# Attention pair ends of a hybrid decoder kernel: bank copies, logarithms and the first value product at other steps

## The chip, the cores and the metric

The kernel runs on the eight cores of one Trainium2 chip, two sequences of 2048 tokens to a core, with no traffic between cores. The metric is the device time in microseconds of the slowest core.

## What is computed

One decoder layer over x of 16 x 2048 x 1024: an attention branch with a low-rank key and value (MLA, 8 heads), a gated linear attention branch (GLA, 4 heads), a merge of both, and a per-layer embedding gate. The change touches only the MLA branch:

```python
cq = rmsnorm(cq, q_norm_g);  q = (cq @ w_uq).reshape(b, s, 8, 64 + 32)
ckv = rmsnorm(ckv, kv_norm_g);  kv = (ckv @ w_ukv).reshape(b, s, 8, 64 + 64)
k_rope = rope(kr, positions);  q_rope = rope(q_rope, positions)
sc = (q_nope . k_nope + q_rope . k_rope) * 96 ** -0.5   # causal
pr = softmax(sc);  o_mla = pr @ v
y_a = (o_mla * silu(gate_mla)) @ w_mla_br
```

## The kernel before

**Passes.** Each core runs three passes one behind the other: M (attention, about 80 to 680 us of the span), G (GLA) and P (merge, output projection, embedding gate). Each engine has its own program, written out in order; engines wait for each other only at semaphores.

**Attention.** Pass M takes the core's 4096 tokens in eight blocks b of 512 queries; blocks 0 to 3 are the first sequence, 4 to 7 the second. A block has four head pairs i, and a pair has `nk(b)` = 4, 8, 12 or 16 steps j, one for each tile of 128 keys; the last four are on the diagonal, with ever fewer query columns (512, 384, 256, 128) and a mask matmul (L397). f counts the steps of the whole pass. In a step TensorE computes the scores of two heads (`scores(f)`, L394) into banks 0 and 1 or 2 and 3 by turns, ScalarE exponentiates both (`weights(f)`, L613) into one of three buffers pT, and TensorE multiplies with the values two steps later (`outputs(f - 2)`, L412). Scores f need the bank that exponential f - 2 frees. The value product of a pair accumulates in bank 4 for one head and bank 5 for the other. V carries 64 columns of ones, so half of each bank is the numerator and the other half the softmax denominator.

**Pair end.** When all value products of a pair are done, `pair_end` has a part on three engines. ScalarE takes the logarithm of both denominators out of the banks into dn (L602, L603) and then exp(-x) of it (L605). VectorE copies the two numerator halves out of the banks into oc (L709, L710). GpSimd multiplies dn by the SiLU gate sg (L512), then oc by dn into ua (L517), and issues its store (L519). The parts stand in the next pair: on ScalarE and VectorE behind step 1, on GpSimd ahead of step 2's units. The next pair's first value product (at step 2) waits with `hold` until both logarithms and both copies are done. The next pair end waits for ua_done.

**Filler.** Between the steps TensorE also prepares block b + 1: `prepare` gives out the units of `UNITS` (T transposes of the normalised tokens, L and K low-rank projections, S sums of squares, G gate, Q queries, R rotary keys, X rotary queries, N keys, V values) by a budget: a unit has a cost in `SHARE`, and every step but a block's last two gets an equal part of the total of 199. `ended(b)` says in which step a unit ends, and ScalarE, VectorE and GpSimd do their part of it (`after`) behind that step. Filler matmuls use banks 6 and 7 by turns. What the prediction names of this: in blocks 1 and 5 the last gate unit ends in the second pair's step 2, and ScalarE then does a sine (L565), and the SiLU of the whole gate (L596), with a table load ahead of the sine and one behind the SiLU; unit R ends in the third pair's step 3, VectorE multiplies it (L686 to L689) and copies (L692), GpSimd rotates it (L500, L501), and VectorE's products of unit X (L696), which free its bank for the first N unit (L364), wait for that rotation. In block 7 there is no filler; banks 6 and 7 are idle.

**After the pass.** ScalarE's first work in pass G (L982) empties the bank that TensorE needs for its second value projection (L837).

Of the kernel before, what the change touches and what calls it, by code (L numbers as in the profile page):

```python
# [36 lines left out]
def _program(known):  # L37
# [48 lines left out]
    with top:  # L86
# [55 lines left out]
        def pass_M(wreg, g_early):  # L142
# [60 lines left out]
            with contextlib.ExitStack() as st_:  # L203
# [28 lines left out]
                st = sb(st_, "stM", [128, 12], F32)  # L232
                powc = sb(st_, "powcM", [128, 2], F32)
# [20 lines left out]
                def score_bank(f):  # L254
                    return 2 * (f % 2)

# [27 lines left out]
                def tensor(pe):  # L284
# [115 lines left out]
                    def outputs(f):  # L400
# [8 lines left out]
                        for hh in range(2):  # L409
                            if j == 0:  # L410
                                hold(4 + hh, den_ln.at(b, i, hh), o_cp.at(b, i, hh))
                            ins = pe.matmul(ps[4 + hh][:, c0:512], lhsT=V[:, T, i, hh:hh + 2, :].rearrange("p a d -> p (a d)"), rhs=pT[f % 3][:, hh, c0:512],  # L412
                                            start=j == 0, stop=j == nk(b) - 1)
# [69 lines left out]
                def gpsimd(pool):  # L483
# [26 lines left out]
                    def pair_end(b, i):  # L510
# [6 lines left out]
                        pool.tensor_tensor(out=ua[:, i, :], in0=oc[:], in1=dn[:], op=ALU.mult).then_inc(*ua_done.mark(b, i))  # L517
                        pool.wait_ge(*ua_done.at(b, i))
# [16 lines left out]
                    for b in range(8):  # L535
# [6 lines left out]
                        for k, (i, j) in enumerate(steps(b)):  # L542
                            if i and j == 2:
                                pair_end(b, i - 1)
                            if b and (i, j) == (0, 2):
# [6 lines left out]
                def scalar(act):  # L552
# [54 lines left out]
                    def weights(f):  # L607
# [3 lines left out]
                        if f >= 3:  # L611
                            act.wait_ge(*pv.at(f - 3))
                        act.activation(out=pT[f % 3][:, :, c0:512], in_=big[:, score_bank(f):score_bank(f) + 2, c0:512], func=AF.Exp,  # L613
# [1149 lines left out]
```

## Time and profile before

| | us |
|---|---|
| median of the two timed runs | 1571.37 (1571.04 and 1571.7) |
| the profiled execution, its own time | 1575.16 |
| its span on the slowest core (core 6) | 1573.6 |
| spans of the eight cores | 1561.6 to 1573.6 |
| mean granted TensorE clock of core 6 | 0.962 of full speed |

The rows below are of core 6. Times are from the start of the span; the profiled execution's time is 1.6 us longer than its span, and 3.8 us longer than the median. A timeline row gives the start, the duration, engine, line, operation, out<-in and how many instructions it stands for; in brackets is the idle time ahead of it and what ended it. Matmul ends are modelled, and a row's duration includes the way through the array: full matmuls of 512 columns that follow each other start 0.216 us apart. Some matmul records are missing.

### The profile page before, as it was taken

Reading aid. Unit: us, or ns where it says so; the run is one execution under the profiler, and the core shown is the slowest. Engines: PE = TensorE matmul, PEld = TensorE weight load, DVE = VectorE, ACT = ScalarE, POOL = GpSimd, SP = SyncE. Lnnn points to the kernel's source line nnn. Section 1 sums busy time; section 2 is a strip of 40 time slices with the busy share of each in tenths; the row PEclk is TensorE's granted clock in tenths of the full one; section 3 lists DMA queues with packets and bytes.
Section 4 is the critical chain, followed back from the end, with each engine's and each line's share of the span. In section 5 each row is a group of like instructions: output and inputs, shape, how many; then the busy total and the mean of one; then the engine's idle time right before and its main releaser. Section 6 shows DMA issues by size and latency. Waiting matters only on the chain.

```text
span 1573.6 us, 25442 instructions; the slowest of 8 cores (1561.6 to 1573.6 us)
## 1 busy us (share of the span) xinstructions
PE 1378.6 (88%) x7101; PEld 647.6 (41%) x7240; DVE 841.6 (53%) x1170; ACT 830.0 (53%) x1185; POOL 427.5 (27%) x570
## 2 busy tenths in 40 slices
PE   3687797889777888899999989999999999999994
PEld 1233343434333433344444444444444444444442
DVE  5766655544765633035655554455555555555555
ACT  2265677778556678965455542343434444443443
POOL 2114222302242213221111112233333333333322
PEclk9789999999999999999999999999999999999997
DMA  9632212111320106169711104313131324231311
GB/s 179 123 119 65 68 55 64 58 58 28 91 68 8 54 7 116 28 125 182 166 46 42 43 26 130 106 58 111 57 111 58 111 59 126 64 117 58 94 36 54
DMA packets 45828, 124.71 MB, mean 79 GB/s; under 512 B 5743, under 2 KB 21376, under 8 KB 42624
## 3 DMA queue, kind: packets, MB, share of 16 engines
q1 hardware_dynamic: 27872, 98.98, 20.7%
q0 software_dynamic: 17824, 24.10, 9.8%
q8 instruction: 67, 1.10, 0.3%
q14 instruction: 65, 0.53, 0.1%
HBM read 105.08 MB, written 35.78 MB: 90 GB/s over the span
## 4 chain that ended last, share of the span: by engine, by line
PE 71%; issue 8%; DVE 7%; ACT 7%; DMA 3%; POOL 2%; DVEq 0%; ACTq 0%; SPq 0%; POOLq 0%; another core or an unknown queue 0%
PE ps L1226 14%; PE ps L1233 7%; PE ps L1348 7%; PE ps L394 7%; PE ps L412 7%; PE ps L1374 6%; PE ps L304 6%; PE ps L839 6%; PE ps L837 2%; DMA wreg<-w_kr 2%; PE ps L1365 2%; ACT pT L613 1%; PE ps L352 1%; PE ps L875 1%; PE ps L1356 1%
## 5 line engine op out<-in xcount | busy, mean ns | idle before, releaser
L613 ACT ACTIVATE pT<-ps 128x1024 bf16<-128x1024 f32 (+1 forms) x320 | 279.5, 892 | 127.9 <-PE ps L397 60.1
L394 PE MATMUL ps<-qT,kT 96*128 96x512 bf16 (+3 forms) x640 | 188.0, 363 | 24.8 <-ACT pT L613 22.6
L412 PE MATMUL ps<-pT,V 128*128 128x512 bf16 (+3 forms) x613 | 175.3, 360 | 24.8 <-ACT dn L602 12.3
L304 PE MATMUL ps<-hT,wreg 128*128 128x512 bf16 (+1 forms) x622 | 164.2, 399 | 18.5 <-DVE hT L663 8.3
L512 POOL TENSOR_TENSOR dn<-dn,sg 128x512 f32<-128x512 f32 x32 | 38.6, 1206 | 317.0 <-ACT dn L605 300.4
L1226 PE MATMUL ps<-hu,wP 128*128 128x512 bf16 x502 | 120.9, 381 | 2.2 <-issue 1.7
L839 PE MATMUL ps<-hTG,wreg 128*128 128x512 bf16 x496 | 117.7, 379 | 4.3 <-DVE qt L1056 3.4
L1226 PE MATMUL ps<-wreg,wP 128*128 128x512 bf16 x494 | 118.9, 379 | 0.9
L1374 PE MATMUL ps<-wpg,x1nT 128*128 128x512 bf16 x502 | 115.0, 379 | 3.4 <-ACT x1nT L1524 2.8
L1252 ACT ACTIVATE sa<-ps 128x512 bf16<-128x512 f32 x112 | 66.3, 592 | 91.7 <-DVE t L1259 52.1
L394 PEld LDWEIGHTS ps<-qT,kT 96*128 96x128 bf16 x640 | 64.5, 101 | 103.4 <-issue 60.9
L304 PEld LDWEIGHTS ps<-hT,wreg 128*128 128x128 bf16 (+1 forms) x640 | 64.4, 103 | 94.4 <-issue 37.3
L412 PEld LDWEIGHTS ps<-pT,V 128*128 128x128 bf16 x640 | 59.3, 101 | 85.1 <-issue 45.0
L1456 POOL TENSOR_TENSOR stP<-stP,powc 128x1 f32<-128x1 f32 x64 | 32.5, 508 | 222.9 <-ACT junkP L1538 205.2
L1531 ACT ACTIVATE sig<-ps,stP 128x1024 f32<-128x1024 f32 x32 | 35.6, 1114 | 108.2 <-PE ps L1374 108.2
L1259 DVE TENSOR_TENSOR t<-ps,sa 128x512 bf16<-128x512 f32 x112 | 74.4, 685 | 29.5 <-PE ps L1233 27.9
L1599 DVE SCALAR_TENSOR_TENSOR et<-ps,stP,gple_bc 128x1024 f32<-128x1024 f32 x32 | 41.1, 1284 | 80.6 <-POOL stP L1458 80.6
L1374 PEld LDWEIGHTS ps<-wpg,x1nT 128*128 128x128 bf16 x512 | 50.0, 98 | 63.1 <-issue 3.1
L1538 ACT ACTIVATE junkP<-xtP 128x1024 bf16<-128x1024 f32 x28 | 29.6, 1057 | 86.1 <-DVE xtP L1609 86.1
L1226 PEld LDWEIGHTS ps<-wreg,wP 128*128 128x128 bf16 x512 | 50.1, 98 | 60.4 <-issue 0.2
L1226 PEld LDWEIGHTS ps<-hu,wP 128*128 128x128 bf16 x512 | 49.5, 98 | 61.4 <-issue 3.1
L671 DVE COPY low<-ps 128x512 f32<-128x512 f32 x72 | 49.2, 688 | 47.7 <-PE ps L304 45.9
(191 smaller groups left out, 2496.2 us busy)
## 6 DMA issues: line engine op xcount, KB each, us to landing
xtP<-x SPq DMA_DIRECT2D x28, 512.0 KB, 4.7
out<-xtP SPq DMA_DIRECT2D x28, 512.0 KB, 3.0
xt<-x SPq DMA_DIRECT2D x16, 512.0 KB, 3.5
hTG<-x SPq DMA_DIRECT2D x16, 512.0 KB, 4.9
hu<-hT SPq DMA_DIRECT2D x8, 1024.0 KB, 4.4
hTG<-hu SPq DMA_DIRECT2D x8, 1024.0 KB, 7.2
hu<-hu SPq DMA_DIRECT2D x4, 2048.0 KB, 11.8
wreg<-hu SPq DMA_DIRECT2D x4, 2048.0 KB, 12.2
```

The costliest lines, as they stand in the source:

```text
L304: ins = pe.matmul(ps[o][0:width, :], lhsT=w[:, k, col:col + width], rhs=hT[:, k, :], start=k == 0, stop=k == 7)
L394: ins = pe.matmul(ps[o][:, c0:512], lhsT=kT[0:96, 2 * i + hh, T * 128:(T + 1) * 128], rhs=qT[b % 2][0:96, 2 * i + hh, c0:512], start=True, ...
L412: ins = pe.matmul(ps[4 + hh][:, c0:512], lhsT=V[:, T, i, hh:hh + 2, :].rearrange("p a d -> p (a d)"), rhs=pT[f % 3][:, hh, c0:512], start= ...
L613: act.activation(out=pT[f % 3][:, :, c0:512], in_=big[:, score_bank(f):score_bank(f) + 2, c0:512], func=AF.Exp, scale=SCALE).then_inc(*pro ...
L671: dve.tensor_copy(out=low[:, low_slot(u), :], in_=ps[bank[b, u]][:]).then_inc(*proj_cp.mark(b, *u))
L839: ins = pe.matmul(ps[o][:], lhsT=wG[:, k, col:col + 128], rhs=hT[:, k, :], start=k == 0, stop=k == 7)
L1226: ins = pe.matmul(ps[b][:], lhsT=wP[:, k, w * 1024 + m * 128:w * 1024 + (m + 1) * 128], rhs=hus[g % 2][:, k, :], start=k == 0, stop=k == 7)
L1233: ins = pe.matmul(ps[b][:], lhsT=(wml, wgl_)[w][:, c, m * 128:(m + 1) * 128], rhs=hus[g % 2][:, 8 + 4 * w + c, :], start=c == 0, stop=c == 3)
L1252: act.activation(out=gate_at(g, m, w), in_=ps[bank["mrg", g, m, w]][:], func=AF.Sigmoid).then_inc(*gated.mark(g, m, w))
L1259: dve.tensor_tensor(out=prod_at(g, m, w), in0=ps[bank["y", g, m, w]][:], in1=gate_at(g, m, w), op=ALU.mult).then_inc(*prod.mark(g, m, w))
L1348: ins = pe.matmul(ps[b + half][:], lhsT=mgs[g % 2][:, m, cs], rhs=wo[:, m, half * 512:(half + 1) * 512], start=m == 0, stop=m == 7)
L1374: ins = pe.matmul(ps[pg_bank(n) + half][:], lhsT=x1nT[n % 2][:, c, :], rhs=wpg[:, c, half * 512:(half + 1) * 512], start=c == 0, stop=c == 7)
```

## The change

The pair end is changed on every engine:

- VectorE copies both whole banks, numerators and denominators, into an oc of twice the size (two copies as before, 128 partitions instead of 64), at the same step as before.
- ScalarE takes the logarithms from that copy, behind step 2 instead of step 1, and waits for each copy.
- GpSimd does its part ahead of step 3's units instead of step 2's, and multiplies oc by dn in two products of 64 partitions each.
- TensorE makes no value product at step 2 of a pair and two at step 3; the first waits only for the copies. So pT has four buffers instead of three.
- In block 7 the pairs 0 and 2 accumulate in banks 6 and 7, pairs 1 and 3 in 4 and 5.
- The statistics tiles st and powc lie in a free part of cst; oc and pT grow.

```diff
-                pT = [sb(st_, "pT%d" % i, [128, 2, 512], BF16) for i in range(3)]
+                pT = [sb(st_, "pT%d" % i, [128, 2, 512], BF16) for i in range(4)]
-                oc = sb(st_, "oc", [128, 512], F32)
+                oc = sb(st_, "oc", [128, 2, 512], F32)
...
+                def out_bank(b, i):
+
+                    return 6 if b == 7 and i % 2 == 0 else 4
...
                         for hh in range(2):
+                            o = out_bank(b, i) + hh
                             if j == 0:
-                                hold(4 + hh, den_ln.at(b, i, hh), o_cp.at(b, i, hh))
+                                hold(o, o_cp.at(b, i, hh))
...
                             scores(f)
-                            if f >= 2:
+                            if f >= 2 and j == 3:
+                                outputs(f - 3)
+                            if f >= 2 and j != 2:
                                 outputs(f - 2)
...
-                        pool.tensor_tensor(out=ua[:, i, :], in0=oc[:], in1=dn[:], op=ALU.mult).then_inc(*ua_done.mark(b, i))
+                        for hh in range(2):
+                            rows = slice(64 * hh, 64 * hh + 64)
+                            pool.tensor_tensor(out=ua[rows, i, :], in0=oc[rows, hh, :], in1=dn[rows, :], op=ALU.mult).then_inc(*ua_done.mark(b, i, hh))
...
-                            if i and j == 2:
+                            if i and j == 3:
                                 pair_end(b, i - 1)
...
                     def pair_end(b, i):
-                        act.wait_ge(*pv.at(at_step[b, i, nk(b) - 1]))
                         if pair_before(b, i):
-                            act.wait_ge(*ua_done.at(*pair_before(b, i)))
-                        act.activation(out=dn[0:64, :], in_=ps[4][64:128, :], func=AF.Ln).then_inc(*den_ln.mark(b, i, 0))
-                        act.activation(out=dn[64:128, :], in_=ps[5][0:64, :], func=AF.Ln).then_inc(*den_ln.mark(b, i, 1))
+                            act.wait_ge(*ua_done.at(*pair_before(b, i), 1))
+                        act.wait_ge(*o_cp.at(b, i, 0))
+                        act.activation(out=dn[0:64, :], in_=oc[64:128, 0, :], func=AF.Ln).then_inc(*den_ln.mark(b, i, 0))
+                        act.wait_ge(*o_cp.at(b, i, 1))
+                        act.activation(out=dn[64:128, :], in_=oc[0:64, 1, :], func=AF.Ln).then_inc(*den_ln.mark(b, i, 1))
...
-                        if f >= 3:
-                            act.wait_ge(*pv.at(f - 3))
+                        if f >= 4:
+                            act.wait_ge(*pv.at(f - 4))
...
-                            if i and j == 1:
+                            if i and j == 2:
                                 pair_end(b, i - 1)
...
-                        dve.tensor_copy(out=oc[0:64, :], in_=ps[4][0:64, :]).then_inc(*o_cp.mark(b, i, 0))
-                        dve.tensor_copy(out=oc[64:128, :], in_=ps[5][64:128, :]).then_inc(*o_cp.mark(b, i, 1))
+                        for hh in range(2):
+                            dve.tensor_copy(out=oc[:, hh, :], in_=ps[out_bank(b, i) + hh][:]).then_inc(*o_cp.mark(b, i, hh))
```

The end of a block's fourth pair moves in the same way, from steps 1 and 2 of the next block's first pair to steps 2 and 3.

On ScalarE, block 5, steps 0 and following of its second pair, before (L613 exponentials of the scores, L602 to L605 the pair end, L565 the sine, L596 the SiLU):

```order
L613 ACTIVATE pT1_32<-ps 128x1024
L613 ACTIVATE pT2_33<-ps 128x1024
L602 ACTIVATE dn_37<-ps 64x512
L603 ACTIVATE dn_37<-ps 64x512
L605 ACTIVATE dn_37<-dn_37 128x512
L613 ACTIVATE pT0_31<-ps 128x1024
L565 ACTIVATE cs_28<-cs_28 128x1024
L596 ACTIVATE sg0_34<-low_22 128x2048
L613 ACTIVATE pT1_32<-ps 128x1024
L613 ACTIVATE pT2_33<-ps 128x1024
```

The same place after (L622 exponentials, L610 to L614 the pair end, L573 the sine, L604 the SiLU):

```order
L622 ACTIVATE pT0_31<-ps 128x1024
L622 ACTIVATE pT1_32<-ps 128x1024
L622 ACTIVATE pT2_33<-ps 128x1024
L610 ACTIVATE dn_38<-oc_37 64x512
L612 ACTIVATE dn_38<-oc_37 64x512
L614 ACTIVATE dn_38<-dn_38 128x512
L573 ACTIVATE cs_28<-cs_28 128x1024
L604 ACTIVATE sg0_35<-low_22 128x2048
L622 ACTIVATE pT3_34<-ps 128x1024
L622 ACTIVATE pT0_31<-ps 128x1024
```

The pair end has moved behind the third exponential and so stands directly ahead of the sine; the number of instructions is the same.

On GpSimd, block 5, the end of the second pair and the key rotation of the next block, before (L512, L517 and L519 the pair end, L500 and L501 the rotation):

```order
L512 TENSOR_TENSOR dn<-dn,sg_35 128x512
L517 TENSOR_TENSOR ua<-oc,dn 128x512
L519 DMA hu<-ua 128x512
L500 TENSOR_TENSOR kr<-low 16x512
L501 TENSOR_TENSOR kr<-low 16x512
```

The same place after (L518, L525 and L527 the pair end, L506 and L507 the rotation):

```order
L518 TENSOR_TENSOR dn<-dn,sg_36 128x512
L525 TENSOR_TENSOR ua<-oc,dn 64x512 x2
L527 DMA hu<-ua 128x512
L506 TENSOR_TENSOR kr<-low 16x512
L507 TENSOR_TENSOR kr<-low 16x512
```

The order is the same here, with one product more; what moves is ScalarE's exponential that it waits for. In blocks 0 and 4 the rotation of the queries (L507 and L508 before) now stands ahead of the second pair's end instead of behind it.

On TensorE, block 5, from step 2 of its third pair, before (L394 scores, L412 value products, L304 filler of unit R, L352 of unit X):

```order
L394 MATMUL ps<-qT1_21,kT_11 128x512 x2
L412 MATMUL ps<-pT0_31,V_12 128x512 x2
L304 MATMUL ps<-hT_19,wreg_6 80x512 x2
L394 MATMUL ps<-qT1_21,kT_11 128x512 x2
L412 MATMUL ps<-pT1_32,V_12 128x512 x2
L352 MATMUL ps<-cqn_25,wreg_6 128x512 x2
```

The same place after (L397 scores, L416 value products, L307 and L355 filler):

```order
L397 MATMUL ps<-qT1_21,kT_11 128x512 x2
L307 MATMUL ps<-hT_19,wreg_6 80x512 x2
L397 MATMUL ps<-qT1_21,kT_11 128x512 x2
L416 MATMUL ps<-pT0_31,V_12 128x512 x2
L416 MATMUL ps<-pT1_32,V_12 128x512 x2
L355 MATMUL ps<-cqn_25,wreg_6 128x512 x2
```

Step 2 has no value product, and step 3 has two.

## Rows read from the trace of the kernel before

**Rows 1.** The page: busy time of TensorE, then the chain by engine.

```profile
PE 1378.6 (88%) x7101; PEld 647.6 (41%) x7240; DVE 841.6 (53%) x1170; ACT 830.0 (53%) x1185; POOL 427.5 (27%) x570
...
PE 71%; issue 8%; DVE 7%; ACT 7%; DMA 3%; POOL 2%; DVEq 0%; ACTq 0%; SPq 0%; POOLq 0%; another core or an unknown queue 0%
```

**Rows 2.** Waits to 780 us: us in total, times, longest.

```profile
PE ps L412 <- ACT dn L602: 12.3, 12, 1.3
...
PE ps L412 <- ACT dn L603: 8.3, 15, 1.7
```

**Rows 3.** Timeline of ScalarE, block 7 between two pair ends.

```profile
613.89 12.59 ACT L613 ACTIVATE pT<-ps 128x1024 bf16<-128x1024 f32 x14
626.86 1.94 ACT L613 ACTIVATE pT<-ps 128x1024 bf16<-128x1024 f32 x2 [0.37 <-PE ps L394]
```

**Rows 4.** Groups by form to 780 us: count, busy us, mean ns, idle before.

```profile
L671 DVE COPY low<-ps 128x512 f32<-128x512 f32 x72 | 49.2, 688 | 47.7 <-PE ps L304 45.9 <-remote 1.2 <-DVE cs L653 0.2
...
L710 DVE COPY oc<-ps 64x512 f32<-64x512 f32 x32 | 22.2, 695 | 1.0
...
L605 ACT ACTIVATE dn<-dn 128x512 f32<-128x512 f32 x32 | 20.1, 630 | 2.9
...
L500 POOL TENSOR_TENSOR kr<-low 16x512 bf16<-16x512 f32 x8 | 10.1, 1257 | 49.2 <-DVE low L689 49.2
```

**Rows 5.** Timeline of all engines, block 6, end of the second pair.

```profile
581.17 0.59 ACT L602 ACTIVATE dn<-ps 64x512 f32<-64x512 f32 x1
...
582.63 0.38 PE L412 MATMUL ps<-pT,V 128*128 128x512 bf16 x1 [1.66 <-ACT dn L603]
...
583.01 1.92 ACT L613 ACTIVATE pT<-ps 128x1024 bf16<-128x1024 f32 x2
...
584.60 1.27 POOL L517 TENSOR_TENSOR ua<-oc,dn 128x512 bf16<-128x512 f32 x1 [0.20 <-POOL dn L512]
...
585.44 0.60 PE L394 MATMUL ps<-qT,kT 96*128 96x512 bf16 x2
```

**Rows 6.** Timeline of all engines, block 5, end of the second pair.

```profile
508.75 1.26 POOL L500 TENSOR_TENSOR kr<-low 16x512 bf16<-16x512 f32 x1
...
510.08 1.26 POOL L501 TENSOR_TENSOR kr<-low 16x512 bf16<-16x512 f32 x1
...
511.45 2.49 DVE L696 TENSOR_TENSOR low<-ps,cs 128x512 f32<-128x512 f32 x4 [2.49 <-POOL kr L501]
...
512.88 0.38 PE L364 MATMUL ps<-ckvn,wreg 128*128 128x512 bf16 x1 [1.32 <-DVE low L696]
```

**Rows 7.** Timeline of all engines, block 3, end of the first pair.

```profile
330.09 0.38 PE L412 MATMUL ps<-pT,V 128*128 128x512 bf16 x1 [1.35 <-DVE oc L709]
```

**Rows 8.** Timeline of all engines, block 5, end of the first pair.

```profile
483.81 0.59 ACT L602 ACTIVATE dn<-ps 64x512 f32<-64x512 f32 x1
...
484.71 0.60 PE L394 MATMUL ps<-qT,kT 96*128 96x512 bf16 x2
...
485.64 1.01 ACT L613 ACTIVATE pT<-ps 128x1024 bf16<-128x1024 f32 x1
...
486.67 1.28 ACT L565 ACT_TABLE_LOAD   x1
...
493.30 0.48 PE L394 MATMUL ps<-qT,kT 96*128 96x384 bf16 x1 [2.58 <-ACT pT L613]
```

**Rows 9.** Timeline of VectorE, block 4, end of the third pair.

```profile
448.69 0.68 DVE L709 COPY oc<-ps 64x512 f32<-64x512 f32 x1
```

**Rows 10.** Timeline of all engines, the end of the attention pass.

```profile
679.02 0.69 DVE L710 COPY oc<-ps 64x512 f32<-64x512 f32 x1
...
680.17 1.08 ACT L982 ACTIVATE soft<-ps 128x512 f32<-128x512 f32 x2
```

**Rows 11.** Busy times by stretch; the granted clock stands behind POOL.

```profile
493.40:499.20 5.80, 5.80 (x22) 2.77 (x22) 1.38 (x2) 2.08 (x3) 0.00 (x0) 0.50 0.00 0
...
509.10:512.80 3.70, 2.46 (x15) 1.27 (x15) 1.35 (x3) 1.41 (x2) 2.17 (x2) 1.00 0.42 79
```

More of the change, by code:

```diff
@@ L226, in pass_M @@
                 qr = sb(st_, "qr", [128, 2, 512], BF16)
[L227 removed]
+                pT = [sb(st_, "pT%d" % i, [128, 2, 512], BF16) for i in range(4)]
                 sg = [sb(st_, "sg%d" % i, [128, 4, 512], BF16) for i in range(2)]
[L229 removed]
+                oc = sb(st_, "oc", [128, 2, 512], F32)
                 dn = sb(st_, "dn", [128, 512], F32)
                 ua = sb(st_, "ua", [128, 4, 512], BF16)
[L232 to L233 removed]
+                st, powc = cst[:, 64:76], cst[:, 76:78]
                 w_at = {n: signal("M_in_" + n) for n in ("wMl", "wMk", "wMb", "wkr", "wuq", "wkk", "wkv", "gin")}
@@ L409, in outputs @@
                         for hh in range(2):
+                            o = out_bank(b, i) + hh
                             if j == 0:
-                                hold(4 + hh, den_ln.at(b, i, hh), o_cp.at(b, i, hh))
-                            ins = pe.matmul(ps[4 + hh][:, c0:512], lhsT=V[:, T, i, hh:hh + 2, :].rearrange("p a d -> p (a d)"), rhs=pT[f % 3][:, hh, c0:512],
+                                hold(o, o_cp.at(b, i, hh))
+                            ins = pe.matmul(ps[o][:, c0:512], lhsT=V[:, T, i, hh:hh + 2, :].rearrange("p a d -> p (a d)"), rhs=pT[f % 4][:, hh, c0:512],
                                             start=j == 0, stop=j == nk(b) - 1)
@@ L516, in pair_end @@
                             pool.wait_ge(*u_out[i].at(b - 1))
-                        pool.tensor_tensor(out=ua[:, i, :], in0=oc[:], in1=dn[:], op=ALU.mult).then_inc(*ua_done.mark(b, i))
-                        pool.wait_ge(*ua_done.at(b, i))
+                        for hh in range(2):
+                            rows = slice(64 * hh, 64 * hh + 64)
+                            pool.tensor_tensor(out=ua[rows, i, :], in0=oc[rows, hh, :], in1=dn[rows, :], op=ALU.mult).then_inc(*ua_done.mark(b, i, hh))
+                        pool.wait_ge(*ua_done.at(b, i, 1))
                         pool.dma_start(out=hu[b, :, 8 + i, :], in_=ua[:, i, :]).then_inc(*u_out[i].mark(b, by=16))
@@ L542, in gpsimd @@
                         for k, (i, j) in enumerate(steps(b)):
-                            if i and j == 2:
+                            if i and j == 3:
                                 pair_end(b, i - 1)
-                            if b and (i, j) == (0, 2):
+                            if b and (i, j) == (0, 3):
                                 pair_end(b - 1, 3)
@@ L610, in weights @@
                         act.wait_ge(*score.at(f))
-                        if f >= 3:
-                            act.wait_ge(*pv.at(f - 3))
-                        act.activation(out=pT[f % 3][:, :, c0:512], in_=big[:, score_bank(f):score_bank(f) + 2, c0:512], func=AF.Exp,
+                        if f >= 4:
+                            act.wait_ge(*pv.at(f - 4))
+                        act.activation(out=pT[f % 4][:, :, c0:512], in_=big[:, score_bank(f):score_bank(f) + 2, c0:512], func=AF.Exp,
                                        scale=SCALE).then_inc(*prob.mark(f))
@@ L623, in scalar @@
                             weights(at_step[b, i, j])
-                            if i and j == 1:
+                            if i and j == 2:
                                 pair_end(b, i - 1)
-                            if b and (i, j) == (0, 1):
+                            if b and (i, j) == (0, 2):
                                 pair_end(b - 1, 3)
@@ L707, in pair_end @@
                         if pair_before(b, i):
-                            dve.wait_ge(*ua_done.at(*pair_before(b, i)))
-                        dve.tensor_copy(out=oc[0:64, :], in_=ps[4][0:64, :]).then_inc(*o_cp.mark(b, i, 0))
-                        dve.tensor_copy(out=oc[64:128, :], in_=ps[5][64:128, :]).then_inc(*o_cp.mark(b, i, 1))
+                            dve.wait_ge(*ua_done.at(*pair_before(b, i), 1))
+                        for hh in range(2):
+                            dve.tensor_copy(out=oc[:, hh, :], in_=ps[out_bank(b, i) + hh][:]).then_inc(*o_cp.mark(b, i, hh))
                     dve.memset(V[:, :, :, 1, :], 1.0).then_inc(*v_ones.mark(0))
```

## The prediction, as it was put on record

> **What bounds the kernel now.** I read the page's busy shares and chain first, then the waits, then the groups of the attention pass, then its timelines. The reader is to see that TensorE is the engine to save on: busy 1378.6 us of 1573.6, with 71% of the chain that ended last [rows 1]. The change touches the attention pass alone, about 80 to 680 us. The waits say what a pair end costs TensorE there: 12.3 us behind the first logarithm and 8.3 behind the second [rows 2]. Some 21 us is therefore all that can be won at these places, and a part of it is in the last block, where ScalarE sets the pace: behind a pair end it does 14 and then 2 exponentials with 0.37 us of idle time between them, and then the next pair end [rows 3]. Elsewhere the question is what the other engines do meanwhile for the next block's preparation, since TensorE waits for that too, in order.
>
> **The change part by part.** Prices first. A bank copy took 695 ns for 64 partitions and 688 for 128; the exponential of 128x512 out of SBUF 630 [rows 4], a logarithm out of the bank 0.59 us [rows 5]. So whole banks cost VectorE nothing more. A logarithm out of SBUF is in no row; between 0.59 and 0.63 it costs 0 to 0.1 us a pair end, and I take 0.1 as part of the sums below. GpSimd's product in two halves: 16x512 took 1257 ns [rows 4], 128x512 1.27 us [rows 5], so fewer partitions save nothing, and two products start 1.33 us apart [rows 6]. I take +1.3 us of GpSimd a pair end; the other end is 0, if half the partitions took half the time.
>
> *What is won.* Take the end of block 6's second pair [rows 5]. TensorE stood 1.66 us behind logarithms that begin at 581.17 (0.22 of it is a product without a record). ScalarE's chain Ln, Ln, Exp took from there to 583.01, 1.84 us. In the new order the third exponential comes first and the chain behind it, and TensorE goes on until the scores of step 5, which need the bank that the fourth exponential frees; that one now stands behind the chain. Third exponential 581.15, chain 582.05, fourth 583.9 to 584.8, its bank released at 585.07 (0.25 later, as between the logarithm's end at 582.38 and the product at 582.63). Up to these scores both orders issue the same matmuls, so the gain is 585.44 - 585.07 = 0.37 us of the 1.4. With F us of filler in a step and T = 0.87 + F for the whole step, step 6's scores start 1.7 + F + 3T behind the chain's old begin before and 3.9 + T after, so the gain is about 3F - 0.44: nothing at F = 0.15, 0.2 at 0.22, 0.5 at 0.32, and the whole stall only above F = 0.6. The filler that a step holds follows from the unit costs: 4.33 of 199 a step in blocks 2 and 6, which is 1.44 matmuls of unit R (0.31 us) at the second end and 0.96 of unit N (0.21) at the third; 6.6 in blocks 1 and 5, 1.5 matmuls (0.32) and more towards unit V at the third. I take 0.6 for the third pair end of blocks 1 and 5, 0.15 for blocks 2 and 6, 0.2 for block 3. At block 3's first end the filler is 1.1 us, and the wait of 1.35 for a copy [rows 7] goes: +1.6 with the second copy's. The first ends of blocks 2 and 6 win nothing, since the next filler unit's bank waits for VectorE, which is behind anyway. Won: 1.2 + 0.3 + 0.2 + 1.6 = 3.3 us. Block 7: 0; the 1.84 us stay on ScalarE and change places, and the other banks end a wait behind which ScalarE is the late one.
>
> *First loss: the SiLU place, blocks 1 and 5, first pair end* [rows 8]. ScalarE did the chain from 483.81, in a time when it would have been idle, one exponential at 485.64, and from 486.67 table load, sine, SiLU, table load and two exponentials without a gap, for which TensorE waits 2.58 us until 493.30. Now the exponential comes first: its scores (484.71, two of 0.216) reach ScalarE at 485.47. The chain starts 1.03 behind it at 486.5 and the table load 1.84 later at 488.35, not 486.67: 1.7 us later, with all that follows. TensorE's wait becomes 4.2. Twice: -3.4.
>
> *Second loss: the key rotation, blocks 1 and 5, second pair end* [rows 6]. GpSimd does the pair end and right behind it, in both orders, the rotation, at 508.75 and 510.08; VectorE's L696 waited 2.49 us for it, and TensorE 1.32 for L696. The pair end now starts one exponential later (+1.0) and is one product longer (+1.3), so L696 starts at 513.8, not 511.45, and TensorE's filler at 515.2, not 512.88. What TensorE wins ahead of it only lengthens the wait, to some 6 us. Twice: -4.6.
>
> *Smaller.* Blocks 2 and 6, the same place: GpSimd is free 0.3 later than needed, -0.6 for both. Blocks 0 and 4: at the first end no wait for a logarithm, +0.4. At the third, the copy of 448.69 [rows 9] needs ua_done of the second: GpSimd now does the query rotation first (until 445.2, two of 1.27), then 1.15 and two products to 449.1; the copy starts at 449.2, and the V copies behind it, for which TensorE waits, 0.5 later than before, so all of the 0.4 and 0.5 more is lost; -1.0 for both blocks. Start of block 4: the logarithm for the sum of squares now stands directly behind the chain and starts 0.3 later, and VectorE and TensorE wait for it: -0.3. End of the pass: the logarithms wait for copies of which the second starts at 679.02 and lasts 0.69; ScalarE's first work for the next pass moves from 680.17 to 681.05 [rows 10], and TensorE, which needs that bank at once, with it: -0.9.
>
> *Sum at an unchanged clock*: 3.3 - 3.4 - 4.6 - 0.6 - 1.0 - 0.3 - 0.9 = -7.5, slower.
>
> *Clock.* Behind the wait of 2.58 us the granted clock was 0.50 (1.2 GHz) for 5.8 us; behind one of 1.4 us at 509.1 it was 1.00 (2.4 GHz) [rows 11]. The wait of near 6 us will have the low level behind it, twice; bounds 0 and 2.9 us each (half of 5.8). I take 1.5 each, since other low stretches may go with shorter stalls: -3.0. Total 10.5 us slower.
>
> The Trainium skill (TensorE: Matmul & The Clock Gate, Part 1) says that sustained activity releases the throttle and idleness brings it back. By that rule the two long waits cost more than their length; the trace agrees with a granted clock of 0.50 behind the wait of 2.58 us.
>
> The profiled execution took 1575.2 us, 3.8 above the median of 1571.4 of the two timed runs. It becomes 1575.2 + 10.5 = 1585.7, the median 1581.9.
>
> **The rivals.**
> A, *the stalls are worth their whole length*. If TensorE had enough filler to reach step 5's scores only after the fourth exponential, the 13 stalls of 1.3 us in blocks 1 to 6 would be saved (16.3 instead of 3.3): 13.0 better, 1568.9, not slower. It decides where F is over 0.6 us at most pair ends. For it: the waits name the logarithms as what TensorE stands behind. Against: the filler there is one or two matmuls a step (0.22 to 0.43 us).
> B, *GpSimd's halves run side by side*, as they touch other partitions. Then 1.3 us less at the rotation in blocks 1, 5, 2 and 6 (0.3 in the last two) and no late ua_done in 0 and 4: 2.6 + 0.6 + 1.0 = 4.2 better, 1577.7. Against: the two products of the rotation touch other partitions too, with nothing between them, and started 1.33 us apart with 1.26 each [rows 6].
> The Trainium skill (GPSIMD Engine Reference, 2.1 Instruction dispatch) says that a core of GpSimd starts the next instruction as soon as its own share of the last is done; that would be rival B, and rows 6 speak against it.
> C, *the low clock spreads*: behind each of six lengthened waits (blocks 0, 1, 2, 4, 5, 6) 2.9 us and not 3.0 in all: 14.4 worse at most, some 10 likely, 1592.
> D, *the units absorb the shifts*, because a later wait of TensorE was as long: then all that moves is 0 to 3 us, 1572.
>
> **How the numbers follow.** Forecast 0.55, A 0.17, B 0.08, C 0.10, D 0.10. The range goes from 1567, below A, to 1592, C. A measurement of this kernel tells 2% (31 us) from no change, and no case comes near it: faster 0.01, same 0.96, slower 0.03.
>
> **What would show it.** In the new profile: TensorE's wait for an exponential behind the SiLU 4.2 us in blocks 1 and 5; a wait of TensorE for L696's successor of near 6 us in these blocks, with a granted clock near 0.5 behind it; value products that no longer wait for logarithms, and score matmuls that wait more for exponentials; an attention pass some 9 us longer and the later passes as long as before. The forecast is wrong if the SiLU place's wait stays at 2.6, if L696's successor starts no later against the scores of its pair, or if the attention pass ends earlier than at 680.

## The result and the profile after

The kernel after took 1584.36 us (median; before 1572.03 beside it). The ratio of the two is 1.0071, 95% interval 1.0058 to 1.0084: 9 to 13 us slower, and no difference by a bound of 2%. Forecast were 10.5 us slower, 1581.9.

The profiled execution spans 1580.0 us on its slowest core, 2. The page, TensorE's busy time and the chain that ended last, as in [rows 1]:

```profile
PE 1384.9 (88%) x7240; PEld 647.7 (41%) x7240; DVE 838.3 (53%) x1170; ACT 830.4 (53%) x1185; POOL 468.9 (30%) x602
...
PE 69%; issue 8%; DVE 8%; ACT 7%; POOL 3%; DMA 3%; DVEq 0%; ACTq 0%; SPq 0%; POOLq 0%
```

GpSimd has 41 us more work, as much as the second product makes (32 times 1.3). All that follows is of core 6, whose rows stand in groups 2 to 11. Its groups by form (the mean of one in ns stands before the second bar, then the idle time before):

```profile
L416 PE MATMUL ps<-pT,V 128*128 128x512 bf16 x425 | 129.3, 389 | 1.7 <-issue 0.4 <-DVE oc L719 0.2
...
L525 POOL TENSOR_TENSOR ua<-oc,dn 64x512 bf16<-64x512 f32 x64 | 85.3, 1333 | 9.0 <-POOL dn L518 6.0
...
L719 DVE COPY oc<-ps 128x512 f32<-128x512 f32 x64 | 41.2, 685 | 68.2 <-PE ps L416 66.7 <-DVE cs L662 1.0
...
L610 ACT ACTIVATE dn<-oc 64x512 f32<-64x512 f32 x32 | 20.1, 627 | 2.5 <-DVE oc L719 1.8
```

The change did what it says: value products (L416) wait for next to nothing any more (0.2 us, for copies), where [rows 2] had 20.6 us for logarithms. The waits of TensorE show where that went:

```profile
PE ps L397 <- ACT pT L622: 42.6, 32, 5.0
PE ps L367 <- DVE low L705: 20.6, 8, 5.8
```

The scores (L397) wait 42.6 us for exponentials, 22.6 before, and the key projection behind the rotation (L367) 20.6 us for L705, where the same line waited 7.5 before. First the rotation's place, block 5, end of the second pair; the rows answer to [rows 6]:

```profile
505.15 1.14 POOL L518 TENSOR_TENSOR dn<-dn,sg 128x512 f32<-128x512 f32 x1 [13.94 <-ACT dn L614]
...
506.49 2.60 POOL L525 TENSOR_TENSOR ua<-oc,dn 64x512 bf16<-64x512 f32 x2 [0.20 <-POOL dn L518]
509.63 0.58 POOL L527 DMA_DIRECT2D hu<-ua  x1 [0.54 <-POOL ua L525]
510.28 1.25 POOL L506 TENSOR_TENSOR kr<-low 16x512 bf16<-16x512 f32 x1
511.61 1.25 POOL L507 TENSOR_TENSOR kr<-low 16x512 bf16<-16x512 f32 x1
512.96 2.48 DVE L705 TENSOR_TENSOR low<-ps,cs 128x512 f32<-128x512 f32 x4 [6.95 <-POOL kr L507]
514.40 0.58 PE L367 MATMUL ps<-ckvn,wreg 128*128 128x512 bf16 x1 [5.79 <-DVE low L705]
```

The rotation stands behind the whole pair end. VectorE is idle for 6.95 us, and TensorE for 5.79. The granted clock (the third number from the end) ahead of that wait and behind it:

```profile
506.10:508.60 2.50, 2.45 (x15) 1.30 (x15) 0.00 (x0) 1.79 (x3) 2.22 (x3) 1.00 0.03 7
514.40:519.00 4.60, 4.38 (x15) 2.14 (x17) 2.71 (x5) 1.41 (x2) 2.48 (x2) 0.51 0.29 57
```

Then the SiLU place, end of the first pair of block 5, against [rows 8]:

```profile
482.91 1.02 ACT L622 ACTIVATE pT<-ps 128x1024 bf16<-128x1024 f32 x1 [1.68 <-PE ps L397]
483.96 0.63 ACT L610 ACTIVATE dn<-oc 64x512 f32<-64x512 f32 x1
484.61 0.63 ACT L612 ACTIVATE dn<-oc 64x512 f32<-64x512 f32 x1
485.33 0.63 ACT L614 ACTIVATE dn<-dn 128x512 f32<-128x512 f32 x1
485.98 1.28 ACT L573 ACT_TABLE_LOAD   x1
...
492.61 0.48 PE L397 MATMUL ps<-qT,kT 96*128 96x384 bf16 x1 [4.99 <-ACT pT L622]
```

The chain stands directly ahead of the table load, as foretold, and TensorE waits 4.99 us (before 2.58). From table load to TensorE's next scores it is 6.63 us in both kernels: nothing behind the load changed.

To see where the loss lies I took the starts of the 320 exponentials of weights in both traces, on every core, and for each block the time from its first exponential to that of the next block (the last block: to its last), after minus before. Medians of eight cores, in us; a block holds the end of the fourth pair of the block ahead, and the forecasts are the prediction's terms put in their blocks, the clock with them:

| block | forecast | measured |
|---|---|---|
| 0 | +0.5 | +0.6 |
| 1 | +4.9 | +6.0 |
| 2 | +0.15 | +0.2 |
| 3 | -1.8 | -2.3 |
| 4 | +0.8 | +0.4 |
| 5 | +4.9 | +6.8 |
| 6 | +0.15 | +0.1 |
| 7 | 0 | -3.3 on five cores, -0.7 on three |
| end of the pass | +0.9 | +0.9 on all eight |

They sum to 9.4 us (block 7 as on the five cores), the forecasts to 10.5. Medians hide that the cores differ: block 0 by -0.9 to +2.9, block 4 by +0.3 to +3.5. From the first exponential to L991 the pass is 8.2 to 16.6 us longer by core, 11.6 in the median. The passes behind it are as long as before within 0.3 us on five cores; on cores 4, 5 and 6 they are 3.1 to 3.2 us shorter. The picture by block is two blocks that lose, one that wins, and a win in block 7 that was not forecast.

### The profile page after: what moved, and what is told of

It is laid out like the page before. It is cut to its first block, busy times and chain, and to the rows that moved or that the text cites. A ratio compares the mean times of both kernels' runs of the same rounds, so it can differ in the third digit from the quotient of the medians.

```text
span 1580.0 us, 25582 instructions; the slowest of 8 cores (1572.4 to 1580.0 us)
## 1 busy us (share of the span) xinstructions
PE 1384.9 (88%) x7240; PEld 647.7 (41%) x7240; DVE 838.3 (53%) x1170; ACT 830.4 (53%) x1185; POOL 468.9 (30%) x602
## 4 chain that ended last, share of the span: by engine, by line
PE 69%; issue 8%; DVE 8%; ACT 7%; POOL 3%; DMA 3%; DVEq 0%; ACTq 0%; SPq 0%; POOLq 0%
PE ps L1235 14%; PE ps L1242 7%; PE ps L1357 7%; PE ps L1383 6%; PE ps L397 6%; PE ps L416 6%; PE ps L848 6%; PE ps L307 5%; PE ps L846 2%; ACT pT L622 2%; DMA wreg<-w_kr 2%; PE ps L1374 2%; DVE oc L719 1%; PE ps L355 1%; PE ps L884 1%
## 5 line engine op out<-in xcount | busy, mean ns | idle before, releaser
L622 ACT ACTIVATE pT<-ps 128x1024 bf16<-128x1024 f32 (+1 forms) x320 | 277.9, 891 | 131.7 <-PE ps L400 72.4
L397 PE MATMUL ps<-qT,kT 96*128 96x512 bf16 (+3 forms) x640 | 186.6, 361 | 43.3 <-ACT pT L622 42.6
L307 PE MATMUL ps<-hT,wreg 128*128 128x512 bf16 (+1 forms) x640 | 166.1, 396 | 22.8 <-DVE hT L672 9.8
L416 PE MATMUL ps<-pT,V 128*128 128x512 bf16 (+3 forms) x640 | 173.4, 361 | 0.4 <-DVE oc L719 0.2
L518 POOL TENSOR_TENSOR dn<-dn,sg 128x512 f32<-128x512 f32 x32 | 37.8, 1182 | 287.6 <-ACT dn L614 287.6
L397 PEld LDWEIGHTS ps<-qT,kT 96*128 96x128 bf16 x640 | 65.0, 102 | 129.7 <-issue 90.1
L307 PEld LDWEIGHTS ps<-hT,wreg 128*128 128x128 bf16 (+1 forms) x640 | 63.7, 103 | 99.3 <-issue 41.0
L525 POOL TENSOR_TENSOR ua<-oc,dn 64x512 bf16<-64x512 f32 x64 | 85.3, 1333 | 9.0 <-POOL dn L518 6.0
L416 PEld LDWEIGHTS ps<-pT,V 128*128 128x128 bf16 x640 | 59.3, 101 | 52.5 <-issue 9.0
L719 DVE COPY oc<-ps 128x512 f32<-128x512 f32 x64 | 41.2, 685 | 68.2 <-PE ps L416 66.7
```

The lines of the kernel that those rows point to most:

```text
L307: ins = pe.matmul(ps[o][0:width, :], lhsT=w[:, k, col:col + width], rhs=hT[:, k, :], start=k == 0, stop=k == 7)
L397: ins = pe.matmul(ps[o][:, c0:512], lhsT=kT[0:96, 2 * i + hh, T * 128:(T + 1) * 128], rhs=qT[b % 2][0:96, 2 * i + hh, c0:512], start=True, ...
L416: ins = pe.matmul(ps[o][:, c0:512], lhsT=V[:, T, i, hh:hh + 2, :].rearrange("p a d -> p (a d)"), rhs=pT[f % 4][:, hh, c0:512], start=j == ...
L525: pool.tensor_tensor(out=ua[rows, i, :], in0=oc[rows, hh, :], in1=dn[rows, :], op=ALU.mult).then_inc(*ua_done.mark(b, i, hh))
L622: act.activation(out=pT[f % 4][:, :, c0:512], in_=big[:, score_bank(f):score_bank(f) + 2, c0:512], func=AF.Exp, scale=SCALE).then_inc(*pro ...
```

## The experiments

All ratios are to the kernel before, by runs on the same chip, with 95% intervals; L numbers of the kernel after are used throughout, though some experiments' lines stand a few off. 0.001 is 1.6 us.

**1. Rotation first.** GpSimd's loop:

```diff
-                            if i and j == 3:
+                            if i and j == (4 if b % 4 == 1 and i == 2 else 3):
                                 pair_end(b, i - 1)
```

> The changed kernel, but GpSimd does the second pair end of blocks 1 and 5 one step later, behind the key rotation. Theory (the loss sits at this place, 3.73 us between the exponentials of the second and the third quarter of these blocks, and is the rotation waiting behind three products and a low clock behind TensorE's 5.8 us): the rotation starts when VectorE's four products are done, TensorE's wait for L705 falls from 5.8 to under 2 us, no half clock behind it, 3.7 us or more back in each block: 7 to 9 us less than the changed kernel, about 1576.5. Rival 1 (the late pair end only moves the wait: GpSimd's query rotation or the third pair's copy now stands behind it): under 3 us less. Rival 2 (the loss is spread over all pair ends): 0 to 1 us less.

Measured: 0.9992 (0.9976 to 1.0009), some 12 us less than the changed kernel. The place, core 6 again:

```profile
502.55 1.25 POOL L506 TENSOR_TENSOR kr<-low 16x512 bf16<-16x512 f32 x1 [14.34 <-DVE low L698]
503.88 1.26 POOL L507 TENSOR_TENSOR kr<-low 16x512 bf16<-16x512 f32 x1
505.34 1.16 POOL L518 TENSOR_TENSOR dn<-dn,sg 128x512 f32<-128x512 f32 x1 [0.20 <-POOL kr L507]
506.70 2.61 POOL L525 TENSOR_TENSOR ua<-oc,dn 64x512 bf16<-64x512 f32 x2 [0.20 <-POOL dn L518]
...
506.67 0.38 PE L367 MATMUL ps<-ckvn,wreg 128*128 128x512 bf16 x1 [1.02 <-DVE low L705]
```

TensorE's wait is 1.02 us instead of 5.79, and the granted clock behind it 1.00 instead of 0.51:

```profile
506.70:511.30 4.60, 4.43 (x24) 1.97 (x25) 4.34 (x8) 2.58 (x4) 3.92 (x4) 1.00 0.28 53
```

From the fourth exponential of the third pair to the first of the fourth, every core is 6.1 us quicker in blocks 1 and 5: 4.8 of wait and, by the difference, 1.3 of low clock. That is more than the 3.7 that the change had cost: TensorE's waits from the second pair's end to L367 were 4.05 us before the change (1.06, 0.24, 1.43, 1.32) and are 1.95 now (0.93, 1.02), so that the stall for logarithms is now saved. The theory holds, and more was won than the 7 to 9 us expected; both rivals fall.

**2. The SiLU place.** ScalarE's loop, for the first pair of blocks 1 and 5:

```diff
-                            if i and j == 2:
+                            if i and j == (1 if b % 4 == 1 and i == 1 else 2):
                                 pair_end(b, i - 1)
```

> The changed kernel, but ScalarE does the first pair end of blocks 1 and 5 a step earlier, as before the change, with its logarithms out of the copy. Theory (1.87 us lost at each of the two places since the chain of 1.9 us stands directly ahead of the table load, the sine and the SiLU): the table load starts about 1.5 us earlier, TensorE's wait behind the SiLU falls from 5.0 to about 3.5 us, 1.5 back in each block: 3 us less than the changed kernel, about 1581.4. Rival (the place is set by the gate projections and VectorE's copies for the SiLU, not by ScalarE's chain): less than 0.5 us in all.

Measured: 1.0058 (1.0040 to 1.0076), by the ratios 2 us less than the changed kernel where 3 were expected. That interval overlaps the one of the changed kernel. The traces are clearer: from the second pair's first exponential to its fourth, blocks 1 and 5 take 1.34 us less on all eight cores, of 1.87 that the change had cost. On core 6 TensorE's wait behind the SiLU is 3.35 us instead of 4.99, and its waits for exponentials are 38.6 us in sum instead of 42.6. The other 0.53 us are not the place's: the copies alone (experiment 9) cost them too.

**3. Both edits**, those of experiments 1 and 2.

> The changed kernel with both edits. Theory (two separate places): the gains add, 10 to 12 us less than the changed kernel, about 1573.5, so within 2 us of the kernel before. Rival (the gain of one place is eaten by the wait at the other): no better than the better one alone, 1576 to 1577.

Measured: 0.9972 (0.9958 to 0.9985), 15.6 us less than the changed kernel by the ratios, more than expected, and less than before the change. The gains of the two places add.

**4. One product on GpSimd.**

```diff
-                        for hh in range(2):
-                            rows = slice(64 * hh, 64 * hh + 64)
-                            pool.tensor_tensor(out=ua[rows, i, :], in0=oc[rows, hh, :], in1=dn[rows, :], op=ALU.mult).then_inc(*ua_done.mark(b, i, hh))
+                        pool.tensor_tensor(out=ua[:, i, :], in0=oc[:, 0, :], in1=dn[:], op=ALU.mult).then_inc(*ua_done.mark(b, i, 1))
```

> The changed kernel with one product of 128 partitions on GpSimd instead of two of 64 (the second head of a pair takes the wrong rows of the copy, so the values differ; the work is the same but for this product). Theory (the second product costs 1.33 us of GpSimd, which shows only where something waits for GpSimd: the key rotation of blocks 1, 5, 2 and 6 and the third pair end of blocks 0 and 4): 1.33 + 1.33 + 0.6 + 1.0 = 4.2 us less than the changed kernel, about 1580.2; TensorE's wait for L705 in blocks 1 and 5 falls from 5.8 to 4.5. Rival (the product is hidden beside TensorE's other waits): under 1 us.

Measured: 1.0022 (1.0008 to 1.0036), 7.7 us less than the changed kernel where 4.2 were expected. The longest wait for L705 fell from 5.8 to 4.4 us, and at the rotation blocks 1 and 5 win 1.3 to 1.4 us each on every core, which is the product. By block, 1 and 5 win 2.9 and 2.8, block 4 0.8, block 2 0.5 and block 6 1.5. So the theory is right at its place and incomplete: the first pair of blocks 1, 4 and 5 is also 1.0 us shorter, on most cores, which the theory did not have.

**5. Both edits and one product**: the diffs of experiments 1, 2 and 4.

> The kernel with both edits, and one product on GpSimd instead of two (the second head of a pair takes the wrong rows of the copy, so the values differ). Theory (a GpSimd product shows only where something waits for GpSimd): in blocks 1 and 5 nothing is left to win, in blocks 2 and 6 1.5 us each, in block 4 0.8: 3 to 4 us less than with both edits, and 4 less than the 7.7 that it won in the changed kernel. Rival (the product costs everywhere, through contention or late buffers): 7 us less again.

Measured: 0.9924 (0.9912 to 0.9937), 7.5 less than with both edits, so near the rival's total. By block the trace has it mostly where the theory said: blocks 1 and 5 0.0, blocks 2 and 6 3.0 and 2.8 (not 1.5), block 4 0.8, blocks 3 and 7 0.0. What was wrong is the size in blocks 2 and 6, and there the clock has a part. In block 2 all 3.0 stand in the third pair, where the rotation is and where a stretch of low clock goes too; in block 6 1.4 stand there on seven cores, with no change of clock, and the rest in the second pair, with less low clock. In blocks 1 and 5 the first pair is again 1.0 shorter on five cores, and the second pair gives 0.5 to 1.1 back, with more low clock: the total of 0.0 does not mean that nothing changed.

**6. Rotation first in blocks 2 and 6 too**, on top of both edits:

```diff
-                            if i and j == (4 if b % 4 == 1 and i == 2 else 3):
+                            if i and j == ({1: 4, 2: 6}.get(b % 4, 3) if i == 2 else 3):
```

> The kernel with both edits, and GpSimd's second pair end of blocks 2 and 6 behind the key rotation as well (three steps later than in the changed kernel). Theory (TensorE waits 2.45 us for L705 there, of which about 2 are GpSimd's pair end ahead of the rotation): 1.5 to 2 us less in each of the two blocks, 3 to 4 less than with both edits. Rival (the wait there is set by VectorE's products and the rotation itself): no change within 1 us.

Measured: 0.9943 (0.9929 to 0.9956), 4.6 less than with both edits; block 2 3.6 (a stretch of low clock went with the wait), block 6 1.9, all others 0. With its two products it is 9 us faster than the kernel before and 20 faster than the changed one. The waits:

```profile
PE ps L367 <- DVE low L705: 7.9, 8, 2.3
```

7.9 us where the changed kernel had 20.6.

**7. The same banks in the last block.**

```diff
-                    return 6 if b == 7 and i % 2 == 0 else 4
+                    return 4
```

> The changed kernel without its other banks in the last block (banks 4 and 5 throughout). Theory (with the first value product a step later the copies are long done when it comes, so other banks release nothing): within 1 us of the changed kernel, about 1584.2, and block 7 as long. Rival (the other banks are what ended the waits of value products in block 7, and with them the low clock seen there before): block 7 is 3 us longer on most cores, 1587.

Measured: 1.0068 (1.0054 to 1.0083), and block 7 the same to 0.02 us on every core. The other banks bring nothing, as the theory had it.

**8. The move alone**, against the changed kernel (besides these lines: the same banks, copies of 64 partitions into one tile, one product, as before the change):

```diff
-                                hold(o, o_cp.at(b, i, hh))
+                                hold(o, den_ln.at(b, i, hh), o_cp.at(b, i, hh))
...
-                        act.activation(out=dn[0:64, :], in_=oc[64:128, 0, :], func=AF.Ln).then_inc(*den_ln.mark(b, i, 0))
+                        act.activation(out=dn[0:64, :], in_=ps[4][64:128, :], func=AF.Ln).then_inc(*den_ln.mark(b, i, 0))
```

> The move alone: logarithms, GpSimd's pair end and the first value product a step later and a fourth weight buffer, as in the changed kernel, but with the kernel before's copies of 64 partitions, logarithms out of the banks, one product on GpSimd and the same banks. Theory (the two losses in blocks 1 and 5 come mostly from the move, which puts the chain ahead of the SiLU and the pair end a step nearer to the rotation; the second product adds 1.33 us at the rotation and some at blocks 0, 2, 4, 6): as the kernel with one product, 1576 to 1578, so about 5 us slower than the kernel before and 8 faster than the changed kernel. Rival (it is the whole-bank copies with their second product that cost, and the move wins alone): at or under the kernel before, 1571 or less.

Measured: 1.0136 (1.0117 to 1.0155), 21 us slower than before and 10 slower than the whole change. Both theory and rival were wrong, by more than 15 us. In its trace TensorE waits for both, logarithms and exponentials:

```profile
PE ps L397 <- ACT pT L619: 26.8, 20, 4.1
...
PE ps L416 <- ACT dn L608: 14.8, 14, 1.4
...
PE ps L416 <- ACT dn L609: 11.3, 22, 1.8
```

The banks now come free only when logarithms are done that stand behind the third exponential, and the value product, a step later, still meets them. In block 7, where ScalarE has hardly any idle time, this costs 5.7 us against the whole change on seven cores, whose clock there is 0.91 and not 1.00, and 3.0 on core 6, at 0.95; in blocks 0, 3 and 6 it costs 1.3 to 2.0 each in the median. I had counted GpSimd and forgotten that the copies are what makes the move possible.

**9. The copies alone**, against the changed kernel (three weight buffers and the same banks besides):

```diff
-                            if f >= 2 and j == 3:
-                                outputs(f - 3)
-                            if f >= 2 and j != 2:
+                            if f >= 2:
                                 outputs(f - 2)
...
-                            if i and j == 2:
+                            if i and j == 1:
                                 pair_end(b, i - 1)
```

The second piece is ScalarE's; GpSimd's step is 2 and not 3.

> The copies alone: whole banks copied, logarithms out of the copy, two products on GpSimd, but every pair end and value product at the step it had before the change, three weight buffers, the same banks in the last block. Theory (a bank is free with its copy, some 0.7 us before its logarithm ends, and ScalarE's chain starts no later, since the copies are done when the exponential ahead of it is; against that the second product costs 1.3 us at the rotation of blocks 1 and 5 and about 1 in 2 and 6): TensorE's waits of 21 us for logarithms become waits of about 10 for copies, of which half is given to waits for exponentials; in all 1 to 5 us less than the kernel before, about 1570. Rival (copies behind other work of VectorE hold the logarithms and the banks up): slower than the kernel before by 3 us or more.

Measured: 1.0013 (1.0002 to 1.0023): slower by 2 us, between theory and rival. The waits turned as expected, but only 6.8 us are left for copies:

```profile
PE ps L397 <- ACT pT L620: 36.6, 30, 4.1
...
PE ps L416 <- DVE oc L717: 6.8, 22, 1.4
```

By block, 3 and 7 win 1.5 and 3.0, and blocks 1 and 5 lose 4.3 and 3.6, of which 2.8 and 2.0 at the rotation, where GpSimd's pair end is one product longer.

**10. The copies alone, rotation first.** On top of experiment 9, in GpSimd's loop:

```diff
-                            if i and j == 2:
+                            if i and j == ({1: 4, 2: 6}.get(b % 4, 2) if i == 2 else 2):
```

> The kernel with the copies alone, and GpSimd's second pair end behind the key rotation in blocks 1, 5, 2 and 6; nothing else moved. Theory (with the rotation ahead of it GpSimd's longer pair end is hidden, and a later value product then gains nothing more of its own, or about 1 us in blocks 2, 3 and 6): the 2.8 and 2.0 us lost at the rotation come back and 1 to 2 more in each of blocks 1 and 5, so 7 to 9 us less than the copies alone, 1566 to 1568. Rival (the move is worth as much as the waits it ended, once the rotation is free): 1570 or more, so that the kernel with both edits and four rotations, 1563.6, is over 6 us faster.

Measured: 0.9955 (0.9939 to 0.9971), 9 us less than the copies alone, as expected. Against experiment 6 (0.9943) the move is worth 2 us or nothing: the intervals overlap. Block by block the two differ more than in sum: with the move (and the early SiLU chain) blocks 1, 5, 2, 6 and 7 are 1.2 to 2.3 us shorter each, and blocks 0, 4 and 3 are 1.8, 2.2 and 1.1 longer. A kernel that moves only where it wins was not tried.

**11. Rotation first in the kernel before**: the diff of experiment 10, on the kernel before.

> The kernel before the change, and GpSimd's second pair end behind the key rotation in blocks 1, 5, 2 and 6. Theory (the rotation waited at most 0.5 us for the shorter pair end in blocks 1 and 5, from VectorE's last product at 508.2 to its start at 508.75, and nothing in 2 and 6): 0 to 1.5 us less than the kernel before, within its noise. Rival (the gain of the rotation's place is independent of the change): 5 us less or more, so that the change itself is worth only half of what the best kernel won.

Measured: 1.0007 (0.9994 to 1.0020): nothing. So experiment 6 does not win what was to be had without the change.

**12. More places**, on top of experiment 6 (GpSimd, then ScalarE):

```diff
-                            if i and j == ({1: 4, 2: 6}.get(b % 4, 3) if i == 2 else 3):
+                            if i and j == ({0: 2, 1: 4, 2: 6}.get(b % 4, 3) if i == 2 else 3):
...
-                            if i and j == (1 if b % 4 == 1 and i == 1 else 2):
+                            if i and j == (1 if (b % 4, i) in ((1, 1), (2, 1), (0, 2)) else 2):
```

> The kernel with the rotation first in four blocks, and two more places: ScalarE's first pair end of blocks 2 and 6 a step earlier (logarithms out of the copy), and the second pair end of blocks 0 and 4 on ScalarE and GpSimd at the step of the kernel before, ahead of the query rotation. Theory (the chain stands directly ahead of the SiLU in blocks 2 and 6 too, and in blocks 0 and 4 the third pair's copy waits for GpSimd's second): 0.5 to 1.3 us less in blocks 2 and 6 each, 0.8 in blocks 0 and 4 each, 2 to 4 less than the last kernel, about 1560.5. Rival (in blocks 0 and 4 the query rotation behind the pair end is what the next projections wait for): blocks 0 and 4 longer by 1 to 2 us each, nothing won in all.

Measured: 0.9941 (0.9929 to 0.9954), and every block the same to 0.05 us in the median. Nothing came of either: neither the chain ahead of the SiLU in blocks 2 and 6 nor the place of the second pair end in blocks 0 and 4 is on the path. What makes the second product cost 1.0 us in the first pair of blocks 1, 4 and 5 (experiments 4 and 5) stays open.

## Why the prediction was right, and which of its steps were off

- *Second loss, the rotation.* Forecast: L696's successor 2.35 us later against the exponentials, a wait near 6 us, and 1.5 of low clock. The first exponential of the third pair, before and after:

```profile
500.77 2.11 ACT L613 ACTIVATE pT<-ps 128x1024 bf16<-128x1024 f32 x2 [1.16 <-PE ps L394]
```

```profile
499.88 1.02 ACT L622 ACTIVATE pT<-ps 128x1024 bf16<-128x1024 f32 x1 [1.24 <-PE ps L397]
```

  From there to VectorE's products it is 10.68 us before (to 511.45) and 13.08 after (to 512.96), so 2.40 later; the wait is 5.79, and the clock behind it 0.51. In all 3.73 us are lost between the fourth exponential of the third pair and the first of the fourth, 3.70 to 3.74 on every core, of which 1.3 is left for the clock. Right, and experiment 1 shows the cause. The Trainium skill (TensorE: Matmul & The Clock Gate, Part 1) says that idleness brings the throttle back; the trace agrees, with this 0.51.
- *First loss, the SiLU.* 1.87 for 1.7, on every core, of which experiment 2 gives the moved chain 1.34. The wait became 4.99, not 4.2: TensorE, free of the stall ahead, also came to it earlier. A wait that grows by 2.4 us cost 1.9.
- *Prices.* The logarithm out of the copy took 627 ns, out of the bank 594: 0.07 a pair end, forecast 0 to 0.1; block 7's pairs show it, 16.76 us before and 16.84 after where no low clock disturbed. GpSimd's half products took 1333 ns each: 1.3 as taken, and rival B falls: the two products, on different partitions, take 2.60 us together. The Trainium skill (GPSIMD Engine Reference, 2.1 Instruction dispatch) says that a core goes on to the next instruction once its own share is done. The prediction read rival B out of that; here the products went one behind the other all the same, and the measurement decides.
- *Winnings.* Block 3 won 2.3 for 1.8, in part by luck: its second pair, where the forecast had the win, is 1.6 us shorter or more on six cores, but its fourth is 1.7 shorter on seven, where a stretch of low clock is gone, and its first is longer on seven. The 0.6 us for the third pair end in blocks 1 and 5 is not there: the fourth pair, in which it would stand, is 0.1 us shorter in block 1 on seven cores and in block 5 on six, 0.5 on the others. With 0.7 us lost in the first pair of blocks 1 and 5 (one GpSimd product instead of two won 1.0 there, experiment 4), and with other low clock behind the SiLU (-1.4 to +1.4 us by core), this is why these blocks lost 6.0 and 6.8 and not 4.9. Rival A would have had blocks 2 and 6 win several us each; in all they won nothing. (Its sum is off too: 13 stalls of 1.3 us are 16.9, not 16.3.)
- *Blocks 2 and 6, forecast 0.3 lost each at the rotation.* This term was too small. The third pair is 1.7 to 2.2 us longer, on all cores but one in block 2 (0.6). On core 6, block 6, TensorE's wait and the clock behind it, before and after:

```profile
593.01 0.38 PE L364 MATMUL ps<-ckvn,wreg 128*128 128x512 bf16 x1 [0.81 <-DVE low L696]
...
593.00:596.40 3.40, 3.33 (x23) 2.03 (x24) 2.41 (x4) 1.86 (x3) 2.19 (x2) 1.00 0.27 32
```

```profile
593.20 0.38 PE L367 MATMUL ps<-ckvn,wreg 128*128 128x512 bf16 x1 [2.45 <-DVE low L705]
...
593.20:596.60 3.40, 3.18 (x15) 1.86 (x17) 1.48 (x3) 0.98 (x2) 2.21 (x2) 0.62 0.27 33
```

  Against the pair's first exponential L367 stands 0.6 us later; the pair is 1.9 longer, so that 1.3 is left for the clock. The blocks as a whole show +0.2 and +0.1 only because other pairs are shorter: the second pairs by 0.4 to 3.0 us, with less low clock on all cores but one in block 2, and the first pair of block 6 by 1.1 to 1.7. That is luck, since no term had it.
- *Block 7, forecast 0.* This step was wrong. It looked at core 6 alone, whose first three pairs before have no low clock; the fourth has (16.94 us before, 16.01 after), and so have cores 4 and 5. On the five other cores the first three have it: 17.7 to 18.3 us before, 16.83 to 16.86 after. First the three pairs on core 0 before:

```profile
600.00:655.00 55.00, 48.06 (x214) 20.45 (x217) 5.06 (x8) 49.29 (x59) 9.01 (x9) 0.91 0.36 64
```

  On core 6 before, the three pairs and then the fourth:

```profile
606.00:660.00 54.00, 47.06 (x237) 21.34 (x241) 5.71 (x9) 50.62 (x61) 11.38 (x12) 1.00 0.45 69
661.00:676.00 15.00, 13.17 (x52) 5.14 (x53) 1.38 (x2) 13.90 (x17) 3.00 (x3) 0.89 0.02 9
```

  And on core 0 after:

```profile
610.00:665.00 55.00, 47.10 (x241) 21.44 (x244) 5.25 (x8) 51.54 (x62) 15.15 (x15) 1.00 0.40 66
```

  The clock is 0.91, 1.00 and 0.89, and 1.00 after: the 3.3 us are the low clock's. It did not go because of other banks (experiment 7), nor because of the move: with the move alone (experiment 8) block 7 stands at 0.91 on seven cores and at 0.95 on core 6, with the copies alone (experiment 9) at 1.00 on all eight, and 3.0 us shorter on the same five. So it went with the copies. By what mechanism is not settled: in experiment 10, which does in block 7 what experiment 9 does, one pair stands at 0.91 on every core, and in experiment 11, which does there what the kernel before does, core 6 has 1.00 throughout.
- *Clock.* 3.0 for the two rotations; by difference 2.7 are left. But the term held only losses at these two places. There were gains of the same size in block 7, and rival C, a low clock behind more of the lengthened waits, came in part: in blocks 2 and 6, as above.
- *End of the pass.* Right. ScalarE waits for the copies as foretold, and its first work for the next pass starts 3.71 us behind the start of the last exponential where it was 2.83, so 0.9 later, on every core:

```profile
680.14 0.63 ACT L610 ACTIVATE dn<-oc 64x512 f32<-64x512 f32 x1 [1.38 <-DVE oc L719]
...
682.09 1.09 ACT L991 ACTIVATE soft<-ps 128x512 f32<-128x512 f32 x2
```

The sum came near because the two large terms were right, and by luck in the small ones: a missed gain of 3 us in block 7 stood against losses in blocks 1 and 5 that were 3 us too small, and in blocks 2 and 6 about as much was lost at the rotation as came back elsewhere.

## What to carry to other kernels

A wait of the busiest engine for a chain of short instructions is worth little when the step behind it needs the next result of the same engine; but moving that chain by one step can put it ahead of work that somebody waits for. Before such a move, list for each engine what stands directly behind the new place, and put the rotation, the table load or whatever feeds the busy engine first: here that turned 11 us of loss into 9 of gain. And take the parts of a change apart: the move alone cost 21 us, the copies alone 2, both 11; with the order mended the copies alone won 7 and both 9, which the intervals do not tell apart.

## What was not expected of the hardware

- A logarithm of 64x512 took 627 ns out of the copy and 594 out of the bank.
- GpSimd took 1333 ns for a product of 64x512 and 1366 for one of 128x512 in the kernel before (means of 64 and 32): rows of half the partitions save 2%.
- The granted clock in the same code differs from core to core in one execution: 0.91 on core 0 and 1.00 on core 6 in block 7 before. The length of a wait does not tell it here: waits of 1.61 us, one each pair, left it at 1.00 in block 7 after; with waits of 1.55 at the same places, experiment 10 has one pair at 0.91 on every core; and before, core 0 had 0.91 with waits of 1.05 to 1.66.
